# Softmax scaling on ScalarE one unit later, with value projections and gate spreading placed among the first attention scores

## The edit

`uv` leaves the loop and `gb1` its place after it; both are placed among scores 0, 1 and 2. The diagonals of `gb1` get four buffers of their own and are built during the `uk` steps. `state` comes after step 1. VectorE only takes the reciprocal of the row sum, one unit later; ScalarE scales the probabilities of unit i - 1 after the exponential of unit i. GpSimd splits `y` in another order of quarters and begins a quarter when its own blocks are there.

```diff
--- before.py
+++ after.py
@@ -81,15 +81,20 @@
         if n < 3:
             g += [("uq", (n, 0), "act"), ("uq", (n, 1), "act")]
         elif n < 7:
-            g += [("uk", n - 3, "act"), ("uv", n - 3, "act")]
+            g += [("uk", n - 3, "act")]
         if n >= 1:
             g += [("qkT", (n - 1, 0), "act"), ("qkT", (n - 1, 1), "act")]
 
         g += [("grnn", n, "act")]
-    g += [("state", 0, "act")] + [("gb1", (c, hf), "act") for c in range(2) for hf in range(2)]
+        if n == 1:
+            g += [("state", 0, "act")]
     for i in range(len(UNITS) + 3):
         if i < len(UNITS):
             g += [("score", i, "act")]
+        if i < 2:
+            g += [("uv", i, "act"), ("gb1", (0, i), "act")]
+        if i == 2:
+            g += [("uv", 2, "act"), ("gb1", (1, 0), "act"), ("uv", 3, "act"), ("gb1", (1, 1), "act")]
         if 0 <= i - 2 < len(UNITS):
             g += [("pT", i - 2, "act")]
         if i >= 3:
@@ -115,7 +120,7 @@
 
 
     spread = lambda name, groups: [((name, q), g) for q, g in enumerate(groups)]
-    plan = spread("y", [("score", i) for i in (0, 1, 2, 3)]) + spread(("ornn", 0), [("score", i) for i in (4, 5, 6, 7)])
+    plan = spread("y", [("score", i) for i in (3, 0, 1, 2)]) + spread(("ornn", 0), [("score", i) for i in (4, 5, 6, 7)])
     plan += spread(("ornn", 1), [("score", i) for i in (10, 12, 13, 14)])
     plan += spread(("gate", 2), [("ornn", b) for b in (4, 4, 5, 5)])
     plan += spread("hT", [("ornn", b) for b in (6, 6, 7, 7)]) + spread("yatt", [("gate", 8), ("gate", 8), ("gate", 9), ("gate", 9)])
@@ -217,7 +222,8 @@
         lgT = view(at_qln, NTOK)[0:NR]
         at_ckvT = take(2 * 512)
         ckvT = view(at_ckvT, 2, 512)
-        diagonal = [view(at_ckvT + 512 * b, 4, P) for b in range(2)]
+        diagonal1 = [view(at_xc + 512 * b, 4, P) for b in range(4)]
+        diagonal2 = [view(at_ckvT + 512 * b, 4, P) for b in range(2)]
         moe_end = top[0]
         at_bc = take(2 * D)
         bc = view(at_bc, 2, D)
@@ -384,6 +390,9 @@
         back, pick = (view(after(MORE * NT, qan_at + QL + KVL), MORE, NT) for _ in range(2))
         ones80 = view(after(OVER * NE, qan_at + QL + KVL), OVER * NE)
 
+        def keys_of(i):
+            return CTX if UNITS[i][1] == 0 else NTOK
+
         def slot_of(key):
             if key in SPLIT_SLOTS:
                 return SPLIT_SLOTS[key][0]
@@ -466,6 +475,7 @@
         w_loaded = [[sem(f"weights{b}_{g}_loaded") for g in range(4)] for b in range(2)]
         w_used = [sem(f"weights{b}_used") for b in range(2)]
         h2hi_ready = sem("h2hi_ready")
+        rsum_ready = sem("rsum_ready")
         S_ready, gathered, xe_ready, sil_ready, hid_ready = (sem(n) for n in (
             "S_ready", "gathered", "xe_ready", "sil_ready", "hid_ready"))
         map_turned, swt_ready, slot_ready = sem("map_turned"), sem("swt_ready"), sem("slot_weight_ready")
@@ -598,7 +608,7 @@
                 whole, hi, lo = split_parts(name, q)
                 if hi_by(name) == "pool":
                     if name == "y":
-                        pool.wait_ge(y_ready, KT)
+                        pool.wait_ge(y_ready, 2 * q + 2 if q else KT)
                     else:
                         pool.wait_ge(loaded[slot_of(name)], 16 * loads(chunk_no[name]))
                         pool.wait_ge(filled, slot_free(SPLIT_SLOTS[name][1], chunk_no[name]))
@@ -619,6 +629,12 @@
 
             def full(kind, which):
                 act.wait_ge(filled, done(kind, which))
+
+            def scale_prob(i):
+
+                act.wait_ge(rsum_ready, i + 1)
+                part = prob[:, i % 3, 0:keys_of(i)]
+                act.activation(part, part, ACT.Copy, scale=rsum[:, i:i + 1]).then_inc(prob_ready, 1)
 
 
             act.dma_start(const, io["consts"]).then_inc(const_in, 16)
@@ -752,15 +768,19 @@
                     act.activation(gtmp[:, which % 2, :], b[:, 0:NTOK], ACT.Gelu_apprx_tanh).then_inc(freed["act"], 1)
                 elif kind == "score":
                     i = which
-                    nk = CTX if UNITS[i][1] == 0 else NTOK
+                    nk = keys_of(i)
                     act.wait_ge(nmax_ready, i + 1)
                     if i >= 3:
                         act.wait_ge(filled, done("pT", i - 3))
                     act.activation(prob[:, i % 3, 0:nk], b[:, 0:nk], ACT.Exp, scale=QK ** -0.5, bias=rmax[:, i:i + 1],
                                    accum_out=rsum[:, i:i + 1]).then_inc(freed["act"], 1)
+                    if i:
+                        scale_prob(i - 1)
                 elif kind == "pT":
                     i = which
-                    nk = CTX if UNITS[i][1] == 0 else NTOK
+                    nk = keys_of(i)
+                    if i == len(UNITS) - 2:
+                        scale_prob(i + 1)
                     if i >= 2:
                         act.wait_ge(filled, done("pv", i - 2))
                     act.activation(pT[:, i % 2, 0:nk], b[:, 0:nk], ACT.Copy).then_inc(freed["act"], 1)
@@ -972,9 +992,14 @@
                     last = tt(x2, rt[:, 2], rt[:, 3], ALU.add)
                 last.then_inc(work_ready, 1)
 
-            def diag(row, c, hf):
+            def invert_sum(i):
+
+                dve.wait_ge(*out_of("score", i))
+                dve.reciprocal(rsum[:, i:i + 1], rsum[:, i:i + 1]).then_inc(rsum_ready, 1)
+
+            def diag(row, c, hf, out):
                 at4 = mcol[:, row + 4 * hf:row + 4 * hf + 4, c:c + 1]
-                tt(diagonal[hf], ident[:, None, :].to_broadcast([P, 4, P]), at4.to_broadcast([P, 4, P]), ALU.mult).then_inc(diag_ready, 1)
+                tt(out, ident[:, None, :].to_broadcast([P, 4, P]), at4.to_broadcast([P, 4, P]), ALU.mult).then_inc(diag_ready, 1)
 
             def first_max(one, v, m):
 
@@ -1132,27 +1157,26 @@
                         dve.wait_ge(cache_in, 32)
                         dve.wait_ge(*out_of("kvlat", NT - 1))
                     head_norm(w)
+                    if kind == "uk":
+                        dve.wait_ge(filled, done("qlT", 2))
+                        diag(G1, which // 2, which % 2, diagonal1[which])
                 elif kind == "grnn":
                     dve.wait_ge(freed["act"], emptied_by[n][1])
                     tt(y[:, which, :], y[:, which, :], gtmp[:, which % 2, :], ALU.mult).then_inc(y_ready, 1)
                 elif kind == "score":
                     i = which
-                    nk = CTX if UNITS[i][1] == 0 else NTOK
+                    nk = keys_of(i)
                     dve.wait_ge(filled, n + 1)
                     chain(dve.tensor_reduce(rmax[:, i:i + 1], b[:, 0:nk], AX.X, ALU.max))
                     ts(rmax[:, i:i + 1], rmax[:, i:i + 1], -QK ** -0.5, ALU.mult).then_inc(nmax_ready, 1)
-                    dve.wait_ge(freed["act"], emptied_by[n][1])
-                    chain(dve.reciprocal(rsum[:, i:i + 1], rsum[:, i:i + 1]))
-                    ts(prob[:, i % 3, 0:nk], prob[:, i % 3, 0:nk], rsum[:, i:i + 1], ALU.mult).then_inc(prob_ready, 1)
+                    if i:
+                        invert_sum(i - 1)
                 elif kind == "pv":
                     h, q = UNITS[which]
                     lo = 64 * (h % 2)
+                    if which == len(UNITS) - 3:
+                        invert_sum(which + 2)
                     dve.tensor_copy(yatt[lo:lo + 64, h // 2, q * P:(q + 1) * P], b[lo:lo + 64, 0:P]).then_inc(freed["dve"], 1)
-                elif kind == "gb1":
-
-                    c, hf = which
-                    dve.wait_ge(filled, done("gb1", (0, hf)) if c else done("uv", 3))
-                    diag(G1, c, hf)
                 elif kind == "ornn":
                     dve.wait_ge(*out_of("gate", which))
                     stt(merged[:, which, :], merged[:, which, :], 1.0, b[:, 0:NTOK], ALU.add, ALU.mult).then_inc(freed["dve"], 1)
@@ -1180,8 +1204,8 @@
                     if which in ((0, 0), (1, 1)):
 
                         for half in range(2):
-                            dve.wait_ge(filled, done("gb1", (1, half)) if t == 0 else done("gb2", (0, half)))
-                            diag(G2, t, half)
+                            dve.wait_ge(filled, done("uv", 3) if t == 0 else done("gb2", (0, half)))
+                            diag(G2, t, half, diagonal2[half])
                     if which == (2, 1):
                         norm_x(9, 8 + t, [t], x2)
                 elif kind == "h2T":
@@ -1490,7 +1514,8 @@
                 elif kind in ("gb1", "gb2"):
                     c, hf = which
                     pe.wait_ge(diag_ready, (4 if kind == "gb2" else 0) + 2 * c + hf + 1)
-                    mm = pe.matmul(b[:, :], ones, diagonal[hf].rearrange("p a b -> p (a b)"), start=True, stop=True)
+                    columns = diagonal1[2 * c + hf] if kind == "gb1" else diagonal2[hf]
+                    mm = pe.matmul(b[:, :], ones, columns.rearrange("p a b -> p (a b)"), start=True, stop=True)
                 elif kind == "mix":
```

## What the kernel has to compute

```python
proj = h @ lw['w_in']            # -> x_rnn, g_rnn, q_lat, kv_lat, k_rope, gate_logits
y_rnn, h_final = rglru_branch(x_rnn, g_rnn, rnn_h0, lw)          # y = (h_f + h_b) * gelu(g_rnn)
q = rms_norm((rms_norm(q_lat, q_a_norm) @ w_uq).reshape(.., 8, 96), q_norm)
k = rms_norm(concat([ckv @ w_uk, k_rope]), k_norm)               # 8 heads
v = (ckv @ w_uv).reshape(.., 8, 64)
p = softmax(q @ k.T * 96 ** -0.5)                                # per head and block of 128 queries
o = p @ v
merged = gates[0] * (y_rnn @ w_o_rnn) + gates[1] * (o @ w_o_mla)
x = x + g1 * (merged @ w_out)                                    # g1, g2: vectors of D, per token group
x = x + g2 * hier_moe(rms_norm(x) * (1 + sc2) + sh2)             # 16 experts, top 2 of one group
```

## The kernel as it stood

| what | value |
| --- | --- |
| median of 3 runs | 760.65 us |
| profiled execution: its time, its span | 755.51 us, 753.5 us |
| TensorE busy | 687.4 us (91%) |
| VectorE, ScalarE, GpSimd busy | 453.6, 261.6, 109.0 us |
| granted TensorE clock, mean | 0.959 |
| first score matmul, last `pv` matmul start | 268.8 us, 350.7 us |
| two groups of `uk` and `uv`, 8 matmuls | 3.60 us |
| GpSimd cast of a ring quarter, 128x1024, mean | 1135 ns |
| table load of ScalarE ahead of the first exponential | 1283 ns |
| exponential of a wide unit, and reading its sum | 582 ns, 192 ns |

### Its profile

How to read it: one execution, slowest core, us unless ns; L and a number is a source line. 1 busy time by engine, 2 the same in 40 slices (tenths; PEclk the granted TensorE clock), 3 DMA queues, 4 the chain that set the end, 5 groups by cost and what they waited for, 6 DMA issues and landing times.

```text
span 753.5 us, 9245 instructions
## 1 busy us (share of the span) xinstructions
PE 687.4 (91%) x3308; PEld 408.9 (54%) x3308; DVE 453.6 (60%) x907; ACT 261.6 (35%) x490; POOL 109.0 (14%) x82
## 2 busy tenths in 40 slices
PE   2799999999899969999999897899999999999993
PEld 0355664445555536878998675544454445433531
DVE  0364227888666466545307755459877767775577
ACT  0501148886455433334323253122122212221111
POOL 2330001000000094304464600000000000000000
PEclk9899999999999976999999898899999999999997
DMA  9993377576000600030336407999999999999962
GB/s 339 366 296 117 113 260 249 204 276 251 4 0 1 223 0 2 1 112 1 113 136 230 165 1 270 341 396 393 394 396 395 393 392 393 395 396 394 393 239 84
DMA packets 77163, 171.84 MB, mean 228 GB/s; under 512 B 3032, under 2 KB 5696, under 8 KB 77120
## 3 DMA queue, kind: packets, MB, share of 16 engines
q1 hardware_dynamic: 74496, 167.52, 60.3%
q0 software_dynamic: 688, 1.57, 1.0%
q10 hardware_dynamic: 1936, 2.18, 0.8%
HBM read 169.53 MB, written 1.73 MB: 227 GB/s over the span
## 4 chain that ended last, share of the span: by engine, by line
PE 40%; DVE 6%; DMA 3%; issue 2%; ACT 1%; POOL 1%; DVEq 0%; SPq 0%; ACTq 0%
PE bank L1622 13%; PE bank L1663 7%; PE bank L1372 3%; DVE mem L887 3%; PE bank L1374 3%; PE bank L1373 3%; PE bank L1554 3%; DMA mem<-in_exp_w 2%; PE bank L1595 2%; POOL ring_r L607 1%; DMA mem<-in_w_o_mla 1%; PE bank L1583 1%; PE bank L1653 1%; PE bank L1636 1%; ACT mem L836 1%
## 5 line engine op out<-in xcount | busy, mean ns | idle before, releaser
L887 DVE TENSOR_TENSOR mem<-mem 128x512 f32<-128x512 f32 (+12 forms) x281 | 160.0, 583 | 42.3 <-ACT mem L711 15.5
L1426 PE MATMUL bank<-mem 128*128 128x384 f32 x384 | 127.6, 488 | 2.9 <-DVE mem L887 2.9
L1622 PE MATMUL bank<-mem 128*64 128x512 f32 x272 | 121.9, 600 | 1.9 <-DMA mem<-in_exp_w 1.1
L1623 PE MATMUL bank<-mem 128*64 128x512 f32 x272 | 121.9, 600 | 0.0
L1426 PEld LDWEIGHTS bank<-mem 128*128 128x128 f32 x384 | 71.6, 190 | 56.6 <-issue 6.7
L887 DVE TENSOR_TENSOR mem<-bank,mem 128x512 f32<-128x512 f32 (+1 forms) x110 | 71.9, 678 | 25.5 <-PE bank L1374 10.8
L607 POOL TENSOR_TENSOR ring_r<-mem,ring_r 128x1024 fp32r<-128x1024 f32 x28 | 68.7, 2480 | 82.4 <-ACT ring_r L671 82.1
L1622 PEld LDWEIGHTS bank<-mem 128*64 128x64 f32 x272 | 37.2, 138 | 79.9 <-issue 76.2
L1663 PE MATMUL bank<-mem 128*64 128x512 f32 x272 | 62.1, 598 | 1.5 <-ACT mem L846 1.5
L856 ACT ACTIVATE ye<-bank,mem 64x512 fp32r<-64x512 f32 x34 | 23.2, 682 | 66.2 <-PE bank L1663 65.8
L887 DVE TENSOR_TENSOR mem<-mem,bank 64x512 f32<-64x512 f32 x17 | 11.8, 692 | 57.2 <-ACT mem L836 57.1
(11 more groups left out here) (232 smaller groups left out, 1121.6 us busy)
## 6 DMA issues: line engine op xcount, KB each, us to landing
mem<-in_exp_w SPq DMA_DIRECT2D x102, 1024.0 KB, 14.1
mem<-in_w_mod SPq DMA_DIRECT2D x12, 2048.0 KB, 8.5
mem<-in_w_in SPq DMA_DIRECT2D x8, 2048.0 KB, 7.7
mem<-in_w_o_rnn SPq DMA_DIRECT2D x2, 2048.0 KB, 10.2
mem<-in_w_out SPq DMA_DIRECT2D x2, 2048.0 KB, 9.4
mem<-in_x_sample SPq DMA_DIRECT2D x2, 1024.0 KB, 9.4
mem<-in_w_o_mla SPq DMA_DIRECT2D x1, 2048.0 KB, 7.5
mem<-in_w_in SPq DMA_DIRECT2D x1, 1536.0 KB, 26.4
```

Source lines behind the costliest of these rows:

```text
L887: return dve.tensor_tensor(out, a, b, op, **kw)
L1426: mm = pe.matmul(b[:, 0:NTOK], w[:, f, P * (which % 4):P * (which % 4) + P], hT[:, f, :], start=(f == 0), stop=(f == KT - 1))
L1622: pe.matmul(banks[0][0:T, :], xk[:, f, :], w1[b][:, f, :], start=(f == 0), stop=(f == KT - 1))
L1623: mm = pe.matmul(banks[0][T:2 * T, :], xk[:, f, :], w3[b][:, f, :], start=(f == 0), stop=(f == KT - 1))
```

## Forecast, written ahead of the run

TensorE was taken as the bound, first by its waits, then by its clock. Gains of 10 or 4 us, weighed alike, less 0.5 us, were entered as 760.65 less about 7: 753.5 us, range 746 to 759.5 us.

## Measured

Faster: a run takes 0.84% less time than it did.

The changed kernel takes 751.44 us, the median of 10 runs, against 759.17 us for the kernel before in the same comparisons. The ratio is 0.9916, with a 95% interval of 0.9895 to 0.9938: 6.4 us less by the ratio, and clear of 0.5%. The profiled execution has a span of 748.9 us (before: 753.5 us). Further down, one execution of the kernel before (1171.81 us) and one of `place_only` (897.02 us) ran at a far lower granted clock (0.559 and 0.744); the medians count them, the ratios leave them out.

A forecast was written before the change was run, and what follows sets the result against it.

The forecast's parts named there:

- The even mixture of 10 and 4 us: At the first product with recurrent output weights: about 10 us gained if the clock holds, near 4 if not, weighed alike.
- the 0.5 us: In the loop before, which the value projections and spreading products leave: 0.5 us taken off for a tighter VectorE.
- nothing is paid twice: Value projections and spreading products fill 3.1 and 3.9 us of TensorE's idle time; the same work leaves the loop before.
- The late weights: Recurrent output weights: load issued near 268 instead of 249.25, ready near 291; first product ends near 292 instead of 303.
- The rival: Weights late, TensorE idle about 6 us before their first product, then some 20 us at half clock: 763 us; slower, chance 0.09.
- some gaps stay: Among the scores: ScalarE's turn per wide unit grows to about 1.8 us, near TensorE's 2.0 us, so some waits remain.
- pass the rest through to the end: After the first product with recurrent weights: the gain reaches the kernel's end, as TensorE's progress triggers every later load; about 7 us.

The follow-up runs named there:

- place_only: The changed kernel with the scaling put back on VectorE, in the same unit; 748.68 us (4 runs), ratio 0.9868 to the kernel before.

## Afterwards

### Why the prediction was right, and where a step of it failed

**The outcome.** 753.5 us was predicted, with 746 to 759.5 us; 751.44 us was measured, 759.17 before, ratio 0.9916. Direction and size held. (The even mixture of 10 and 4 us less the 0.5 us is 6.5 us, which gives 754.15 us and not 753.5; the slip changes nothing here.) The main cause is that the stretch in which TensorE was idle before the first transposes is filled, and its clock stays up behind it. With the scaling left on VectorE and the rest of the change in place the kernel took 748.68 us (ratio 0.9868, 0.9815 to 0.9921), with the scaling alone 756.39 us (0.9967, 0.9947 to 0.9986). Of what was placed there the four spreading products are enough: with the value projections back in the loop, and the scaling on ScalarE as in the changed kernel, it took 748.08 us (0.9872, 0.9825 to 0.9919), with the clock at 1.00 from 260 to 350 us. Whether it is their place or their diagonals, which are now built ahead of time, was not separated; the kernel before waits 2.9 us for these diagonals.

**TensorE was idle and then slow.** The prediction said that TensorE's waits between 260 and 276 us come first and half clock after them. It held: busy time in the two stretches of 8 us went from 4.86 and 4.05 to 8.00 and 7.38 us, and from 276 to 284 us the clock went from 0.50 to 1.00. In this kernel the clock is the larger part: without the move of the scaling the first transposes start 2.6 us earlier (269.6 against 272.2), but from there to the first product with the recurrent output weights it takes 17.8 us instead of 26.7, at a mean clock of 0.94 instead of 0.55. That the clock itself costs time was shown by adding work: ten unwanted products in the idle stretches of the kernel with only its scaling moved kept the clock at 1.00 and brought 756.39 down to 752.20 us. The Trainium skill, "TensorE: Matmul & The Clock Gate", section "What's actually happening", puts it so that the slow clock is the resting state and activity lifts it; the run with the ten products agrees, as its clock stayed at 1.00 where it had been 0.66 and 0.50.

**The loop that the projections left.** The prediction said that nothing is paid twice and took 0.5 us off for a tighter VectorE there. The changed kernel has a new wait of 1.22 us for VectorE at 237.82 us, and from 190 to 200 us a mean clock of 0.83 in its first trace and 1.00 in its second. With the projections back in the loop the first transposes start 3.4 and 1.6 us earlier than in these two traces. The term was mis-sized, and the move of the projections is not shown to gain anything.

**The late weights.** Expected: asked for near 268, there near 277, split near 291, and the first product with them at an end near 292. Measured: asked for at 269.12, GpSimd's first split at 277.02, TensorE's wait for the last quarter over at 290.80, the product done by 292. The stall was 2.07 us, and the clock fell to 0.80 in the stretch behind it. With the value projections put back into the loop, stall and dip vanish and the median is 748.08 us, though the interval of its ratio overlaps that of the changed kernel. The rival, 6 us of idle time and then some 20 us at half clock, did not come.

**The scaling on ScalarE.** Two sizes were off. The duration was taken from a copy out of a bank, 482 ns; the scaling took 606 ns. By the Trainium skill, "ScalarE: Activation LUTs", section "What ACT_TABLE_LOAD costs", where an instruction with one operand read per partition is priced at 186 + 93 + 0.833 ns for each element, an estimate is 599 ns; the trace agrees. And "some gaps stay" was not given a price: between 250 and 345 us the transposes wait 5.7 us for the scaling. What the move to ScalarE is worth by itself shows in the kernel with nothing else changed: the first product with the recurrent weights starts 7.3 us earlier, with the mean clock up from 0.55 to 0.82 on the way there, but the kernel is only 2.5 us faster.

**The step that failed: "pass the rest through to the end".** The prediction reckoned about 10 us won at the first product with the recurrent weights if the clock held, and passed it on whole. 13.6 us were won at its start and about 11 at its end, but then more was given back: from its start to the last score the kernel before took 46.7 us and the changed one 52.3, and from there to the last product with the values 5.1 and 7.2 us. That is 7.7 us, of which the prediction had priced only the wait for the weights. Three sources are visible up to the last score, where 5.6 us are lost. The wait for the weights is 2.1 us. The low clock (a mean of 0.97 over 52.3 us) is at most 1.6 us, an estimate from these two numbers. And the scaling on ScalarE is about 2.6 us: with it alone moved, weights early and clock at 1.00, the same stretch takes 49.3 us instead of 46.7, and TensorE's waits for ScalarE between 285 and 345 us rise from 2.4 to 4.9 us. These three make 6.3 us for 5.6, so they account for it roughly and not exactly; putting the scaling back with the weights still late brought 52.3 (in the second trace 55.1) only to 51.8 us, and that part stays open. Behind the last score 2.1 us are lost. At full clock the tail takes 6.4 us with the scaling on ScalarE (the changed kernel's second trace) and 5.1 us with units 10 to 23 scaled on VectorE again, so 1.3 us are the scaling's, and the rest goes with a clock of 0.87 in the first trace. In the tail ScalarE waits 1.16 us for the last reciprocal, which VectorE takes only after a product with the values. With units 10 to 23 on VectorE the time fell from 750.21 to 747.84 us on the same chip (ratios 0.9907 and 0.9868, with overlapping intervals of 0.9875 to 0.9938 and 0.9835 to 0.9901). The sum came out well partly by luck: a loss that was left out stood against a gain at the first product that was larger than the even mixture of 10 and 4 us that had been entered.

**Where scaling on ScalarE does help.** VectorE's scaling of a wide unit lasts far longer while GpSimd splits weights. In the timeline of the kernel before, one with a split under way and one without:

```profile
276.52 1.88 DVE L891 TENSOR_SCALAR mem<-mem 128x384 f32<-128x384 f32 x1
...
292.60 0.42 DVE L891 TENSOR_SCALAR mem<-mem 128x384 f32<-128x384 f32 x1
```

The 895 ns that the prediction started from is the mean of both kinds. On ScalarE a scaling takes 0.606 us in the mean. From the first transposes to the first product with the recurrent weights the whole change takes 15.5 us, and 17.8 us without the move of the scaling, so the move gains about 2.3 us there; some of it is clock (1.00 against 0.94). In the tail, where nothing covers the chain, it loses about 1.3 us. The Trainium skill, "SBUF — State Buffer", section "SBUF: two separate sides", says that VectorE in its two-port mode and GpSimd lock each other out for a whole instruction; 1.88 against 0.42 us agrees with that.

### What to carry to other kernels

Fill a stretch in which the matrix engine waits on a first, cold chain with products that stand elsewhere in the program and depend on nothing recent; look at the clock behind the stretch too, which here was worth more than the idle time. Before a product is moved later, ask which load waits for its operand's slot, and what covers the place that it leaves: here the four value projections were not needed, and their move brought late weights and a new wait in the loop. And move a step to another engine by stage, not for a whole loop: here 606 ns on ScalarE beat VectorE's 1.88 us beside GpSimd's splits, and in the kernel with nothing else changed 7.3 us won at the start of the stage came out as 2.5 us at the end.

### What the runs showed of the hardware that was not expected

The half clock can last long or briefly after idle stretches that begin alike (4.86 us busy of 8 from 260 to 268 us in the kernel before and in the one with only its scaling moved, then 4.05 and 5.27). With TensorE busy for 6.25 and 7.16 us of 8 it stayed at 0.50 in the kernel before until about 296 us; with a stretch of 4 us that was wholly busy in the kernel with only its scaling moved it was back at 0.99 from 280 us on. And TensorE could be busy for only 5.93 us of 8 in the changed kernel, with the clock at 0.98 in that stretch and 0.80 in the next.

A product that computes nothing wanted paid for itself: about 6.5 us of them (0.65 us each, a pair of passes of 384 columns) went into waits, delayed the first transposes by 1.4 us, and left the kernel 4.2 us faster between medians.
